# First modulation by column groups on TensorE, keys and values slice by slice behind it

## The chip, the cores and the metric

The kernel runs on all eight NeuronCores of one Trainium2 chip. Each core computes 128 rows of the output (its own token tile) and for them goes through keys, values and recurrence of the whole sequence of 1024 tokens. The metric is the device time in microseconds of the slowest core. The engines of a core have these short names in the profile: PE is TensorE, PEld its weight loads, DVE VectorE, ACT ScalarE, POOL GpSimd, SP the engine that issues all DMAs here (SPq its queue).

## The reference, cut to what matters

All of it is float32, with x of 1024 by 1024 and w_ada of 1024 by 6144.

```python
mod = (c_act @ w_ada[layer] + b_ada[layer])[:, None, :]     # c_act = silu(c), one row of 1024
sh1, sc1, g1, sh2, sc2, g2 = jnp.split(mod, 6, axis=-1)
h = rmsnorm(x, norm1_w[layer]) * (1.0 + sc1) + sh1
proj = h @ w_in[layer]
cq, k, v, ki, wi, rq, rf, ri, rg, gates = jnp.split(proj, IN_POINTS, axis=-1)
cq = rmsnorm(cq, q_norm_w[layer])
q, qi = cq @ w_uq, cq @ w_uq_idx
# index scores = sum over 8 heads of relu(qi . ki) * wi; the 256 best keys of each query are kept
attn = dsa_attention(q, k, v, qi, ki, wi, rel_bias)
# ... HGRN2 recurrence over rq, rf, ri, rg, lb_logits; gates; residual; FFN; final norm
```

The change concerns sh1 and sc1 (the first 2048 columns of w_ada), the norm and transposition of x, and the projections cq, wi, ki, k and v.

## The kernel before, in words

Every engine has one program written out by hand, executed in order, and waits on semaphores. A matrix product in near-float32 precision is made as `product` (L868 to L870): each operand is split into a rounded part `hi` (ACT, L443 for weights, L663 for h) and a rest `lo` (POOL or DVE, L451 for weights; DVE L1280 or POOL L540 for h), and three matmuls add hi·hi, hi·lo and lo·hi.

**The start.** SP loads x (eight tiles of 512 KB), small vectors, then the first two parts of w_ada as eight chunks `ada1`, each of 128 rows by 2048 columns (1 MB, 8 KB runs), then `first` (the weights of cq, wi, ki; 1.6 MB), `kv` (1 MB), `uq` (1 MB), the level masks, a reload of the bias rows and lb_logits. ACT squares x tile by tile (L645), ACT and DVE form rstd, DVE scales x (L1259), PE transposes it in 16 groups of four tiles (L863) and ACT copies each group from PSUM (L652). DVE multiplies each ada1 chunk by c and adds it up over the eight chunks (L1266, L1269). Only when all eight are in, 16 matmuls with a column of ones (L896) sum over the partitions and DVE forms `mod` (L1271, L1272).

**First slices.** h is made in eight slices k of 128 features by 1024 tokens: DVE modulates (L1283), ACT rounds (L663), DVE or POOL takes the rest (L1280, L540). PE multiplies a slice with its `first` weights (9 matmuls). After all eight slices PE goes through the eight slices once more for keys and values (12 matmuls each); between them it turns the bias rows (L922, four times, ACT copies each at L657), transposes the normed cq (L947) and multiplies it with uq (L955, L960).

**After it.** Index logits of eight heads (the 64-row products from 112.4 us on), ReLU on ACT (L690), the weighted sum on DVE (L1336), then a 32-round binary search for the 256th score (L1355), alone on DVE for some 90 us, while PE projects rf and ri, in the same program order behind the logits. DVE's order ahead of the logits: bias copies aside it is cqT (L1301), the three operations on lb_logits (L1305 to L1307), then the rest of qi (L1309), on which PE's first index logit waits.

Of the kernel before, what the change touches and what calls it, by code (L numbers as in the profile page):

```python
# [23 lines left out]
I32 = mybir.dt.int32  # L24
# [27 lines left out]
W_FIRST = LORA + NIH + P  # L52
NONCAUSAL = -3.0e38
# [12 lines left out]
def emit(nc, ctx, T):  # L66
# [76 lines left out]
    junk, qiT_hi, qiT_lo = at(O_VV, D), at_r(O_VV, 4, P), at_r(O_VV + 512, 4, P)  # L143
    brow, flip, vrows, cqn = at(O_VV + 1024, 384)[0:NH, :], at(O_VV + 1536, P), at(O_VV + 1664, P), at(O_VV + 1792, LORA)
    acc_e, acc_l = at(O_ACC, 2 * D), at(O_ACC, 4 * D)
# [48 lines left out]
    const_loaded = sem("const_loaded")  # L194
    valid_loaded = sem("valid_loaded")
    brow_stored = sem("brow_stored")
    mask_loaded = sem("mask_loaded")
    bias_loaded = sem("bias_loaded")
    lb_loaded = sem("lb_loaded")
    grow_loaded = sem("grow_loaded")  # L200
    bias_added = sem("bias_added")
    own_loaded = sem("own_loaded")
    fin_loaded = sem("fin_loaded")
    out_stored = sem("out_stored")
# [3 lines left out]
    xn_ready = sem("xn_ready")  # L208
# [11 lines left out]
    bias_ready = sem("bias_ready")  # L220
# [42 lines left out]
    bias_full = sem("bias_full")  # L263
# [16 lines left out]
    rt_full = sem("rt_full")  # L280
    mt_full = sem("mt_full")
    ht_full = sem("ht_full")
# [51 lines left out]
    offsets = {"A0": O_ADA, "A1": O_ADA + SLOT, "A2": O_SPLIT, "A3": O_SPLIT + SLOT, "R0": O_RAW, "R1": O_RAW + SLOT}  # L334
    offsets.update({f"B{i}": O_HI + SLOT * i for i in range(6)})
    full_of = {s: i for i, s in enumerate(offsets)}
    slot_full = [sem(f"slot_full{i}") for i in range(len(offsets))]
    fills, tenant = [0] * len(offsets), {}
    chunks, pieces = {}, []
    FIRST_RING = [O_SPLIT + PIECE * i for i in range(4)]  # L340
    SECOND_RING = [O_LO + 4 * PIECE + PIECE * i for i in range(4)] + [O_VV + PIECE * i for i in range(4)]
    split_tenant, splits, rests = {}, 0, {"dve": 0, "pool": 0}

    def chunk(name, slot, dims, src, cuts=None, ring=None, rest_by=(), summed=None):

        nonlocal splits
        slot_of = full_of[slot]
        fills[slot_of] += 1
# [23 lines left out]
    for k in range(KD):  # L372
        chunk(("ada1", k), f"A{k % 4}", (1, 2 * D), rows_of(w_ada, k, 1, 0, 2 * D), summed=(ada_summed, k + 1))
    for q in range(2):
        chunk(("first", q), f"R{q}", (4, W_FIRST), rows_of(T["w_first"], 4 * q, 4, 0, W_FIRST), [2 * W_FIRST] * 2, FIRST_RING, ("pool",))
    chunk("kv", "A0", (KD, 2 * P), rows_of(w_in, 0, KD, C_K, 2 * P), [PIECE] * 2, FIRST_RING, ("pool",))
    chunk("uq", "A1", (4, 512), T["w_both_uq"].rearrange("(k p) c -> p k c", p=P), [SLOT])
# [11 lines left out]
    for k in range(ADA_EVEN):  # L389
        ada_chunk(k, 0, "A0", (ada_summed, KD + k + 1))  # L390
# [30 lines left out]
    H_LO_POOL = (3, 6)  # L421
# [34 lines left out]
    def _(sp):  # L456
        def load(*names):
            for name in names:
                c = chunks[name]
                if c["before"]:  # L460
                    reader, value = c["before"]
                    sp.wait_ge(reader, value)
                sp.dma_start(c["dst"], c["src"]).then_inc(slot_full[c["slot"]], 16)
# [10 lines left out]
        sp.dma_start(rb_sb[:, :], T["rel_bias"]).then_inc(const_loaded, 16)  # L474
        sp.dma_start(bk_sb, T["bucket_steps"]).then_inc(const_loaded, 16)
        load_x(range(3, NT))
        load(*[("ada1", k) for k in range(5)])
        sp.dma_start(valid[:, :], T["tile_valid"]).then_inc(valid_loaded, 16)
        sp.wait_ge(brow_ready, 1)
        sp.dma_start(bias_d, brow).then_inc(brow_stored, 16)  # L480
        load(("ada1", 5), ("ada1", 6), ("ada1", 7), ("first", 0), ("first", 1), "kv", "uq")
        sp.dma_start(mask_wide.bitcast(I32), T["level_masks"].rearrange("p (u t) -> p u t", u=8)).then_inc(mask_loaded, 16)

        sp.wait_ge(brow_stored, 16)
        sp.dma_start(bias_rev, bass.AP(bias_d.tensor, 0, [[1, P], [384, NH], [1, 256]])).then_inc(bias_loaded, 16)
        sp.wait_ge(tr_full, 16)
        sp.dma_start(lbr, T["lb_logits"].rearrange("(o l) c -> o l c", o=1).broadcast_to([P, 2, RW])).then_inc(lb_loaded, 16)
        load(("rf", 0), ("rf", 1), *[("ada2", n) for n in (0, 1, 2, 3, 4)], ("ri", 0), *[("ada2", n) for n in (5, 6, 7)], ("ri", 1),
# [9 lines left out]
        for i, part in enumerate((2, 5)):  # L498
            sp.dma_start(gate_bias[i], T["b_ada"][:, part * D:(part + 1) * D]).then_inc(grow_loaded, 16)
        sp.dma_start(x_own, x_d[OWN]).then_inc(own_loaded, 16)  # L500
        load(*[name for name, _, _ in last[6:14]])
        sp.wait_ge(cols2_full, 1)
        sp.dma_start(fin_row, T["final_norm_w"].rearrange("(o d) -> o d", o=1).broadcast_to([P, D])).then_inc(fin_loaded, 16)
        load(*[name for name, _, _ in last[14:]])
        for hf in range(2):
            cols = slice(hf * HALF, (hf + 1) * HALF)
            sp.wait_ge(y_ready, hf + 1)
            sp.dma_start(T["out"][:, cols], tmp[:, cols]).then_inc(out_stored, 16)
        sp.wait_ge(out_stored, 32)

    @block.gpsimd
    def _(pool):
# [11 lines left out]
        pool.memset(flip, 0.0)  # L524
        link(pool.memset(cmask[:, :], 0.0))
# [9 lines left out]
        for e in range(4):  # L535
            split_lo(pool, "pool", e)
            if e in (1, 2):
                k = H_LO_POOL[e - 1]
# [14 lines left out]
        for name, sums in (("kv", ()), (("rf", 0), ()), (("rf", 1), (1,)), (("ri", 0), (2,))):  # L553
# [62 lines left out]
        pool.wait_ge(ada_summed, KD + ADA_EVEN)  # L616
# [5 lines left out]
        pool.wait_ge(grow_loaded, 32)  # L622
# [8 lines left out]
    def _(act):  # L631
# [11 lines left out]
        for t in range(NT):  # L643
            act.wait_ge(x_loaded[t // 2], 32)
            link(act.activation(junk, x_tok[:, t, :], ACT.Square, accum_out=ss[:, t:t + 1]))  # L645
            if t % 4 == 3:
                act.wait_ge(mean_ready, t // 4 + 1)
                act.activation(rstd[:, 8 + t - 3:8 + t + 1], ss[:, 8 + t - 3:8 + t + 1], ACT.Sqrt).then_inc(root_ready, 1)
        for g in range(16):
# [3 lines left out]
        act.wait_ge(ada_summed, KD)  # L653

        def bias_copy(j):
            act.wait_ge(bias_full, j + 1)
            act.activation(bias8[:, 2 * j:2 * j + 2, :], bank[7].rearrange("p (h j) -> p h j", h=2), ACT.Copy).then_inc(bias_ready, 1)  # L657

        for e in range(4):
            split_hi(act, e)  # L660
            for k in (2 * e, 2 * e + 1):
                act.wait_ge(h_ready, k + 1)
                act.activation(h_hi[:, k, :], h_raw[:, k, :], ACT.Copy).then_inc(h_hi_ready, 1)  # L663
        for e in chunks["kv"]["pieces"]:
            split_hi(act, e)

        act.wait_ge(ring_used, used(("first", 1)))
        act.activation(cqn, bank[6][:, 0:LORA], ACT.Square, accum_out=ss[:, 16:17]).then_inc(cqsq_done, 1)
        act.wait_ge(mean_ready, 3)
        act.activation(rstd[:, 16:17], ss[:, 17:18], ACT.Sqrt).then_inc(root_ready, 1)  # L670
        act.wait_ge(cq_rstd, 1)
        act.activation(cqn, bank[6][:, 0:LORA], ACT.Copy, scale=rstd[:, 17:18]).then_inc(cqn_ready, 1)
        for hf in range(2):
            act.activation(kiT_hi[:, hf * HALF:(hf + 1) * HALF], bank[4 + hf], ACT.Copy).then_inc(kit_ready, 1)
        for j in range(4):
            bias_copy(j)
# [4 lines left out]
        act.wait_ge(ring_used, used("kv"))  # L681
# [11 lines left out]
        act.wait_ge(lb_loaded, 16)  # L693
# [71 lines left out]
        def recurrence_out(part):  # L765
# [9 lines left out]
            else:  # L775
                act.wait_ge(rt_full, 1)
# [28 lines left out]
        for x in range(2):  # L805
            act.wait_ge(mt_full, x + 1)
# [53 lines left out]
    def _(pe):  # L860
# [18 lines left out]
        pe.wait_ge(vec_loaded, 16 * 6)  # L879
        pe.transpose(bank[7][:, 0:V_END], vrows[0:V_END, :], ident[0:V_END, 0:V_END]).then_inc(vt_full, 1)  # L880
        pe.wait_ge(const_loaded, 32)
        pe.matmul(bank[6][0:NH, 0:384], rb_sb[:, :], bk_sb, start=True, stop=True).then_inc(brow_full, 1)
        for g in range(16):
            hf, k = divmod(g, KD)
            pe.wait_ge(xn_ready, 4 * hf + 4)
            if g == 8:
                pe.wait_ge(ada_summed, KD - 2)
            if g >= 4:
                pe.wait_ge(turned, g - 3)
            turn4(bank[g % 4], [x_tok[:, 4 * hf + t, k * P:(k + 1) * P] for t in range(4)]).then_inc(tr_full, 1)  # L890

        pe.wait_ge(consts_ready, 1)
        pe.wait_ge(vcol_ready, 1)
        pe.wait_ge(ada_summed, KD)
        for i in range(16):
            last = pe.matmul(bank[7][:, i:i + 1], acc_e[:, i * P:(i + 1) * P], ones[:, 0:1], start=True, stop=True)  # L896
        last.then_inc(cols_full, 1)


        own = slice(OWN * P, SEQ)  # L900
        pe.wait_ge(brow_ready, 1)
        for k in range(KD):
            e = k // 2
            hi, lo = use(e, 2, W_FIRST)
            pe.wait_ge(h_lo_pool if k in H_LO_POOL else h_lo_dve, H_LO_RANK[k])
            q, first, end = k % 2, k == 0, k == KD - 1
            split = LORA + NIH
# [6 lines left out]

        def turn_bias(j):

            if j:
                pe.wait_ge(bias_ready, j)
            else:
                pe.wait_ge(bias_loaded, 16)  # L920
                pe.wait_ge(mod_ready, 1)
            pe.matmul(bank[7], flip, bias_rev[:, 2 * j:2 * j + 2, :], start=True, stop=True).then_inc(bias_full, 1)  # L922

        turn_bias(0)


        def keys_values(ks):
            for k in ks:
                e = chunks["kv"]["pieces"][k // 4]
# [701 lines left out]
```

## Time and profile before

| what | value |
| --- | --- |
| median of 3 runs | 513.35 us (509.26 to 513.36) |
| the profiled execution, its own time | 513.3 us |
| its span, slowest core (7) | 511.6 us |
| spans of all cores | 500.8 to 511.6 us |
| busy: PE, DVE, ACT, POOL | 81%, 71%, 50%, 45% |
| mean granted clock, core 7 | 0.930 |
| HBM read | 96.08 MB, 189 GB/s over the span |

The profile is of core 7. Busy shares are averages over stages with different limits, so the chain of waits (the work that ended last, followed back step by step) has to be read for the stage in question. Some 1.7 us of the profiled time lie outside its span.

### The profile page before, as it was taken

What the parts mean: (1) busy time and instruction counts of PE and PEld (TensorE: products, weight loads), DVE (VectorE), ACT (ScalarE), POOL (GpSimd) and SP (SyncE); (2) the same over time, 40 slices, a digit from 0 to 9 for tenths busy, and PEclk for the clock granted to TensorE, in tenths of its full rate; (3) what the DMA queues carried; (4) which work ended last, traced back from release to release, by engine and by line L of the source; (5) the groups of instructions that cost most, each with busy time, mean ns of one, the idle gap of its engine ahead of it and who ended that gap; (6) DMA issues with size and microseconds to landing.
All of it is one profiled execution on the core that took longest, in us unless ns stands there. A gap on an engine that the chain in (4) does not pass through costs nothing.

```text
span 511.6 us, 5284 instructions; the slowest of 8 cores (500.8 to 511.6 us)
## 1 busy us (share of the span) xinstructions
PE 416.7 (81%) x1973; PEld 332.0 (65%) x1973; DVE 365.2 (71%) x439; ACT 254.5 (50%) x330; POOL 229.8 (45%) x116
## 2 busy tenths in 40 slices
PE   1225669999999899868999994979859899999984
PEld 0125547788887688646656784868638688878753
DVE  0296692128899969999899557474795697797685
ACT  1924352028312431765554485442825576777681
POOL 1000274030307969993997175430721063344340
PEclk9986598999999999979999896989979799999998
DMA  8989942012049454274530679411618299999951
GB/s 220 335 275 302 253 146 83 0 50 115 1 166 322 147 187 164 69 261 164 183 147 1 255 228 334 170 42 53 204 73 309 72 321 317 342 331 334 343 221 41
DMA packets 23539, 96.95 MB, mean 190 GB/s; under 512 B 1893, under 2 KB 5080, under 8 KB 17370
## 3 DMA queue, kind: packets, MB, share of 16 engines
q1 hardware_dynamic: 23514, 96.62, 56.1%
q8 instruction: 15, 0.25, 0.2%
q14 instruction: 10, 0.08, 0.1%
HBM read 96.08 MB, written 0.54 MB: 189 GB/s over the span
## 4 chain that ended last, share of the span: by engine, by line
PE 36%; DVE 36%; DMA 10%; issue 8%; ACT 7%; POOL 1%; SPq 1%; DVEq 0%; ACTq 0%; POOLq 0%
PE pp L868 9%; PE pp L869 8%; PE pp L870 8%; DVE region L1355 7%; DVE rounded L451 6%; DMA region<-in_w_ada 4%; DVE region L1326 3%; PE pp L1121 3%; DMA region<-in_w_ffn_down 3%; DMA region<-in_w_gate_up 2%; PE pp L1129 2%; DVE region L1269 2%; DVE rounded L1280 2%; PE pp L1063 2%; ACT rounded L443 1%
## 5 line engine op out<-in xcount | busy, mean ns | idle before, releaser
L868 PE MATMUL pp<-rounded,rounded 128*128 128x512 f32 (+3 forms) x420 | 172.1, 413 | 30.2 <-POOL rounded L451 9.9
L451 POOL TENSOR_TENSOR rounded<-region,rounded 128x1024 fp32r<-128x1024 f32 (+2 forms) x39 | 100.3, 2583 | 169.5 <-ACT rounded L443 169.5
L869 PE MATMUL pp<-rounded,rounded 128*128 128x512 f32 (+3 forms) x420 | 163.7, 393 | 0.0
L870 PE MATMUL pp<-rounded,rounded 128*128 128x512 f32 (+3 forms) x420 | 163.3, 392 | 0.0
L443 ACT ACTIVATE rounded<-region 128x1024 fp32r<-128x1024 f32 (+2 forms) x124 | 119.8, 1016 | 66.5 <-DMA region<-in_w_in 36.7
L451 DVE TENSOR_TENSOR rounded<-region,rounded 128x1024 fp32r<-128x1024 f32 (+1 forms) x85 | 128.9, 1561 | 19.7 <-ACT rounded L443 19.4
L868 PEld LDWEIGHTS pp<-rounded,rounded 128*128 128x128 f32 (+1 forms) x420 | 80.8, 193 | 61.0 <-issue 22.9
L869 PEld LDWEIGHTS pp<-rounded,rounded 128*128 128x128 f32 (+1 forms) x420 | 81.1, 194 | 16.4 <-issue 2.2
L870 PEld LDWEIGHTS pp<-rounded,rounded 128*128 128x128 f32 (+1 forms) x420 | 80.9, 193 | 16.5
L546 POOL TENSOR_TENSOR region<-region 128x2048 f32<-128x2048 f32 x9 | 43.1, 4793 | 47.8 <-ACT region L704 34.2
L863 PE MATMUL pp<-ident,region 128*128 128x128 f32 x114 | 20.2, 344 | 30.4 <-issue 14.4
L1355 DVE TENSOR_SCALAR_CACHE_REDUCE region<-region,ss 128x1024 bf16<-128x1024 f32 x32 | 40.9, 1277 | 0.9
L863 PEld LDWEIGHTS pp<-ident,region 128*128 128x128 f32 x114 | 17.8, 181 | 34.3 <-issue 15.1
L704 ACT ACTIVATE region<-region,c_act 128x2048 f32<-128x2048 f32 x9 | 18.0, 1998 | 23.3 <-DMA region<-in_w_ada 23.3
L1121 PE MATMUL pp<-region 128*128 128x128 f32 x128 | 19.4, 315 | 11.3 <-DVE region L1451 11.3
L1121 PEld LDWEIGHTS pp<-region 128*128 128x128 f32 x128 | 18.1, 225 | 13.9 <-DVE region L1451 13.4
L1326 DVE SCALAR_TENSOR_TENSOR region<-region,c_act 128x2048 f32<-128x2048 f32 x5 | 16.7, 3338 | 3.8 <-DMA region<-in_w_ada 3.6
L758 ACT ACTIVATE region<-region,cmask 128x1024 f32<-128x1024 f32 x8 | 9.2, 1148 | 19.8 <-DVE cmask L1460 19.8
L1269 DVE SCALAR_TENSOR_TENSOR region<-region,c_act 128x2048 f32<-128x2048 f32 x7 | 16.5, 2351 | 3.6 <-DMA region<-in_w_ada 3.1
L532 POOL TENSOR_SCALAR penalty<-valid 128x8 f32<-128x8 f32 x1 | 2.0, 2029 | 34.3 <-DMA valid<-in_tile_valid 34.3
L1129 PE MATMUL pp<-region 128*64 128x128 f32 x128 | 16.5, 287 | 0.9 <-DVE region L1467 0.9
L1467 DVE COPY region<-pp 128x512 f32<-128x512 f32 x8 | 5.5, 692 | 16.0 <-PE pp L1121 16.0
(216 smaller groups left out, 515.1 us busy)
## 6 DMA issues: line engine op xcount, KB each, us to landing
region<-in_w_ada SPq DMA_DIRECT2D x24, 1024.0 KB, 8.7
region<-in_w_in SPq DMA_DIRECT2D x17, 1024.0 KB, 6.0
region<-in_w_gate_up SPq DMA_DIRECT2D x16, 1024.0 KB, 7.2
region<-in_w_ffn_down SPq DMA_DIRECT2D x11, 1024.0 KB, 11.2
region<-in_w_gate_up SPq DMA_DIRECT2D x8, 768.0 KB, 8.7
region<-in_x SPq DMA_DIRECT2D x9, 512.0 KB, 7.5
region<-in_w_out SPq DMA_DIRECT2D x4, 1024.0 KB, 12.7
region<-in_w_branch_rec SPq DMA_DIRECT2D x2, 1024.0 KB, 7.8
```

The source lines that it names most:

```text
L443: act.activation(p["hi"], p["raw"], ACT.Copy).then_inc(hi_ready, 1)
L451: engine.tensor_tensor(p["lo"], p["raw"], p["hi"].bitcast(F32), ALU.subtract).then_inc(lo_dve if name == "dve" else lo_pool, 1)
L546: pool.tensor_tensor(acc, acc, chunks[("ada2", 2 * k + part)]["dst"][:, 0, :], ALU.add).then_inc(ada_pool, 1)
L863: last = pe.transpose(dst[:, c * P:(c + 1) * P], a, ident[:, :])
L868: pe.matmul(out, ah, bh, start=start, stop=False)
L869: pe.matmul(out, ah, bl, start=False, stop=False)
L870: return pe.matmul(out, al, bh, start=False, stop=stop)
L1121: last = pe.matmul(bank[4 + x][:, c * P:(c + 1) * P], wide[h % 2][:, (4 * x + c) * P:(4 * x + c + 1) * P], diag[h % 2], start=True, stop=True)
L1129: last = pe.matmul(bank[7][HD * g:HD * (g + 1), r * P:(r + 1) * P], v_tok[:, c, HD * g:HD * (g + 1)], pT[h % 2][:, c, :], start=c == 0, st ...
L1269: dve.scalar_tensor_tensor(acc_e, c["dst"][:, 0, :], c_act[:, k:k + 1], acc_e, ALU.mult, ALU.add).then_inc(ada_summed, 1)
L1326: dve.scalar_tensor_tensor(acc_l[:, 0:2 * D], c["dst"][:, 0, :], c_act[:, k:k + 1], acc_l[:, 0:2 * D], ALU.mult, ALU.add).then_inc(ada_sum ...
L1355: link(dve.tensor_scalar(chosen[r % 2], score, bound.bitcast(F32), None, ALU.is_ge, ALU.add, accum_out=count))
```

## The change

What it does:

1. w_ada's first 2048 columns come in four column groups g of 256 shift and 256 scale columns instead of eight row chunks. Each group is two chunks of 512 rows; each chunk is two DMAs of 1 KB runs. `first` and `kv` come in four pairs of slices, each behind its group.
2. The sum over rows is made on PE: c stands in column 0 of a zeroed 32-column block (`c32`), and eight float32 matmuls of 512 columns a group write to four 32-partition strips of PSUM bank 7. ACT copies the bank (`keep_rows`), four one-column matmuls (`turn_rows`) sum the strips. DVE's L1266 and L1269 go.
3. x is no longer scaled on DVE: PE multiplies it with a diagonal of rstd (`x_diag`), a float32 matmul in place of a transpose. Every second tile's square goes to DVE.
4. PE alternates first_slice and keys_values; POOL takes the rests of h slices 1, 3 and 5; ACT and PE handle the bias rows behind or among these.
5. lb_logits is loaded when uq has been used, since uq now lies in x's region where lb_logits goes; the level masks' copy (L1288) moves behind cqT on DVE. Several semaphores are merged.

The diff, cut to its core (the rest is renamed semaphores):

```diff
+    for g in range(GROUPS):                       # GROUPS = 4
+        for half in range(2):
+            src = w_ada[half * HALF:(half + 1) * HALF, 0:2 * D].rearrange("(k p) (two c) -> p k two c", p=P, two=2)
+            chunk(("ada1", 2 * g + half), ("R0", "R1", "A2", "A3")[(2 * g + half) % 4], (4, 2, 2 * P), [src[:, :, two, g * 2 * P:(g + 1) * 2 * P] for two in range(2)],
+                  summed=(vec_mult, 2 * g + half + 1))
+        chunk(("first", g), f"F{g % 3}", (2, W_FIRST), ..., [2 * W_FIRST], PAIR_RING, ("pool",))
+        chunk(("kv", g), f"K{g % 3}", (2, 2 * P), ..., [4 * P], PAIR_RING, ("pool",))
+    chunk("uq", "X", (4, 512), ...)               # offsets["X"] = O_X + 5120
 # SP
+        load(("ada1", 0), ("ada1", 1), ("first", 0), ("kv", 0), ("ada1", 2), ("ada1", 3), ("first", 1), ("kv", 1))
         sp.wait_ge(brow_ready, 1)
+        sp.dma_start(bias_d, brow).then_inc(stored, 16)
+        load(("ada1", 4), ("ada1", 5), ("ada1", 6), ("ada1", 7), ("first", 2), ("kv", 2), ("first", 3), ("kv", 3))
 ...
+        load("uq")
+        sp.dma_start(mask_wide.bitcast(I32), ...).then_inc(lb_loaded, 16)
+        load(("rf", 0))
+        sp.wait_ge(ring_used, used("uq"))
         sp.dma_start(lbr, ...).then_inc(lb_loaded, 16)
 # POOL
+        for e in range(2 * GROUPS):
+            if e in H_LO_PLACE:                   # {3: 1, 5: 3, 7: 5}
+                k = H_LO_PLACE[e]
                 pool.wait_ge(h_hi_ready, k + 1)
                 pool.tensor_tensor(h_lo[:, k, :], ...).then_inc(h_lo_pool, 1)
+            split_lo(pool, "pool", e)
 # ACT
+        def keep_rows(g):
+            act.wait_ge(vec_mult, 2 * g + 2)
+            act.activation(acc_e[g % 2], bank[7]..., ACT.Copy).then_inc(rows_kept, 1)
+        square(0); square(2); root(0); keep_turned(0); square(4); keep_turned(1); square(6); keep_turned(2); root(1)
+        for g in range(3, 14):
+            keep_turned(g)
+        keep_rows(0); split_hi(act, 0); keep_turned(14); split_hi(act, 1); keep_turned(15)
+        for k in range(KD):
+            if k % 2 and k < KD - 1:
+                keep_rows(k // 2 + 1)
+            act.wait_ge(h_ready, k + 1)
+            act.activation(h_hi[:, k, :], h_raw[:, k, :], ACT.Copy).then_inc(h_hi_ready, 1)
+            if k < 2 * GROUPS - 2:
+                split_hi(act, k + 2)
+        keep_bias(0)
+        act.wait_ge(ring_used, used(("kv", GROUPS - 1)))
         act.activation(cqn, bank[6][:, 0:LORA], ACT.Square, ...)
+        keep_bias(1)        # then the root, keep_bias(2), cqn, keep_bias(3), kiT_hi
 # PE
+        def turn_x(g): ...  # pe.matmul(bank[g % 4][...], x_tok[...], x_diag[...]) for four tiles
+        def rows_sum(g):
+            if g:
+                pe.wait_ge(mod_ready, g)
+            for half in range(2):
+                c = chunks[("ada1", 2 * g + half)]
+                pe.wait_ge(slot_full[c["slot"]], c["full"])
+                for i in range(4):
+                    last = pe.matmul(bank[7][32 * i:32 * i + 32, :], c32[:, 4 * half + i, :], c["dst"][:, i, :, :]..., start=half == 0, stop=half == 1)
+                last.then_inc(vec_mult, 1)
+        for g in range(14):
+            turn_x(g)
+        rows_sum(0); turn_x(14); turn_x(15); turn_rows(0)
+        for g in range(GROUPS):
+            first_slice(2 * g)
+            keys_values(2 * g)
+            if g + 1 < GROUPS:
+                rows_sum(g + 1)
+            first_slice(2 * g + 1)
+            if g + 1 < GROUPS:
+                turn_rows(g + 1)
+            else:
+                turn_bias(0)
+            keys_values(2 * g + 1)
+        for j in range(1, 4):
+            turn_bias(j)
+        pe.wait_ge(bias_ready, 4)
         # then the transposes of cqn, both uq products, the index logits
 # DVE
+        def modulated(g):
+            dve.wait_ge(cols_full, g + 1)
+            ...                                   # three small operations on mod, then h_raw of slices 2g and 2g+1
+        for g in range(GROUPS):
+            modulated(g); h_rest(2 * g); h_rest(2 * g + 1)
 ...
+        dve.wait_ge(lb_loaded, 32)                # behind cqT
+        dve.tensor_copy(lvl_mask[:, :, :], mask_wide.bitcast(I32)).then_inc(mask_ready, 1)
         ...                                       # the three operations on lb_logits
         dve.wait_ge(qi_ready, 1)
         dve.tensor_tensor(qiT_lo, ...).then_inc(qi_lo_ready, 1)
```

## Rows read from the trace of the kernel before

**Rows 1.** The page's chain that ended last: shares by engine.
```profile
PE 36%; DVE 36%; DMA 10%; issue 8%; ACT 7%; POOL 1%; SPq 1%; DVEq 0%; ACTq 0%; POOLq 0%
```

**Rows 2.** The chain in order of time: start us, us, what.
```profile
36.78 10.26 DMA region<-in_w_ada
...
49.55 5.37 PE pp L896 x32
...
72.14 2.94 POOL rounded L540
...
112.43 0.43 PE pp L868
...
137.31 1.28 DVE region L1355
```

**Rows 3.** The same chain, from mod to the first slice of h.
```profile
54.94 0.18 DVE mod L1271
...
55.35 0.82 DVE region L1283
...
56.20 1.07 ACT rounded L663
...
57.29 1.23 DVE rounded L1280
```

**Rows 4.** Timeline: start us, us, engine, line; first turns, first product, cq's square.
```profile
23.15 5.78 PE L863 MATMUL pp<-ident,region 128*128 128x128 f32 x32 [9.92 <-DVE region L1259]
...
58.66 0.56 PE L868 MATMUL pp<-rounded,rounded 128*128 128x264 f32 x1 [3.76 <-DVE rounded L1280]
...
83.28 0.38 ACT L668 ACTIVATE region<-pp 128x256 f32<-128x256 f32 x1 [7.46 <-PE pp L870]
```

**Rows 5.** Chain pieces that give a price on PE.
```profile
83.24 0.86 PE pp L922 x2
...
84.33 0.23 PE pp L869
...
100.69 1.78 PE pp L955 x16
...
315.04 3.78 PE pp L1121 x16
...
348.11 3.64 PE pp L1129 x32
...
392.12 3.46 PE pp L1181 x32
```

**Rows 6.** Stretches: us, busy of PE, PEld, DVE, ACT, POOL, PEclk, DMA share, GB/s.
```profile
53.00:54.00 1.00, 1.00 (x6) 1.00 (x6) 0.00 (x0) 0.00 (x0) 0.07 (x1) 0.50 0.93 240
66.10:67.00 0.90, 0.00 (x0) 0.03 (x1) 0.90 (x1) 0.00 (x0) 0.90 (x2) 1.00 0.75 294
74.20:77.90 3.70, 0.06 (x1) 0.00 (x0) 3.70 (x2) 1.61 (x2) 3.70 (x3) 1.00 0.00 0
78.70:81.10 2.40, 2.40 (x8) 1.92 (x7) 0.00 (x0) 0.00 (x0) 2.40 (x2) 0.50 0.00 0
```

**Rows 7.** Groups by line from 0 to 120 us: count, busy us, mean ns, idle before.
```profile
L657 ACT ACTIVATE bias<-pp 128x512 f32<-128x512 f32 x4 | 2.4, 602 | 7.4 <-PE pp L922 7.4
L1288 DVE CAST lvl_mask<-region 128x1024 uint8<-128x1024 int32 x1 | 2.3, 2318 | 0.0
L882 PE MATMUL pp<-region 32*8 32x384 f32 x2 | 1.4, 823 | 0.0
L1306 DVE TENSOR_TENSOR region<-region 128x512 f32<-128x512 f32 x1 | 0.7, 692 | 0.0
L645 ACT ACTIVATE region<-region 128x1024 f32<-128x1024 f32 x8 | 8.4, 1053 | 0.2
```

**Rows 8.** DMA issues: KB and median us from issue to landing.
```profile
region<-in_final_norm_w SPq DMA_DIRECT2D x1, 512.0 KB, 5.1
region<-in_lb_logits SPq DMA_DIRECT2D x1, 512.0 KB, 17.2
```

More of the change, by code:

```diff
@@ L524, in _ @@
         pool.memset(flip, 0.0)
+        pool.memset(c32, 0.0)
         link(pool.memset(cmask[:, :], 0.0))
@@ L642, in _, with square, root, keep_turned @@
         act.activation(brow, bank[6][0:NH, 0:384], ACT.Copy).then_inc(brow_ready, 1)
-        for t in range(NT):
+        def square(t):
             act.wait_ge(x_loaded[t // 2], 32)
[L645 to L649, printed above, removed]
+            if t:
+                act.wait_ge(sq_act, t // 2)
+            act.activation(junk, x_tok[:, t, :], ACT.Square, accum_out=ss[:, t:t + 1]).then_inc(sq_act, 1)
+        def root(hf):
+            act.wait_ge(mean_ready, hf + 1)
+            act.activation(rstd[:, 8 + 4 * hf:12 + 4 * hf], ss[:, 8 + 4 * hf:12 + 4 * hf], ACT.Sqrt).then_inc(root_ready, 1)
+        def keep_turned(g):
             hf, k = divmod(g, KD)
@@ new lines, in _ @@
+        square(0)
+        square(2)
+        root(0)
+        keep_turned(0)
+        square(4)
+        keep_turned(1)
+        square(6)
+        keep_turned(2)
+        root(1)
+        for g in range(3, 14):
+            keep_turned(g)
+        keep_rows(0)
+        split_hi(act, 0)
+        keep_turned(14)
+        split_hi(act, 1)
+        keep_turned(15)
+        for k in range(KD):
[5 more added lines that the diff above has]
+                split_hi(act, k + 2)
@@ L888, in _ @@
             if g >= 4:
                 pe.wait_ge(turned, g - 3)
[L890 to L897, printed above, removed]
+            for t in range(4):
+                last = pe.matmul(bank[g % 4][:, t * P:(t + 1) * P], x_tok[:, 4 * hf + t, k * P:(k + 1) * P], x_diag[:, 4 * hf + t, :], start=True, stop=True)
@@ new lines, in turn_x @@
+            last.then_inc(tr_full, 1)
+        def rows_sum(g):
[5 more added lines that the diff above has]
+                for i in range(4):
+                    last = pe.matmul(bank[7][32 * i:32 * i + 32, :], c32[:, 4 * half + i, :], c["dst"][:, i, :, :].rearrange("p two c -> p (two c)"), start=half == 0, stop=half == 1)
+                last.then_inc(vec_mult, 1)
@@ L900, in _, with turn_rows @@
+        def turn_rows(g):
+            pe.wait_ge(rows_kept, g + 1)
+            for two in range(2):
+                for q in range(2):
+                    i = 2 * g + q + KD * two
+                    last = pe.matmul(bank[7][:, i:i + 1], acc_e[g % 2][:, two, q * P:(q + 1) * P], ones[:, 0:1], start=True, stop=True)
+            last.then_inc(cols_full, 1)
         own = slice(OWN * P, SEQ)
[L901 to L904, printed above, removed]
+        split = LORA + NIH
@@ L911, in _, with keys_values @@
                 last = product(bank[4 + hf], hi[:, q, split:], lo[:, q, split:], h_hi[:, k, cols], h_lo[:, k, cols], first, end)
+            if q:
+                last.then_inc(ring_used, 1)
+        def keys_values(k):
+            g, q = divmod(k, 2)
+            hi, lo = use(2 * g + 1, 2, 2 * P)
+            for part in range(2):
+                c = slice(part * P, (part + 1) * P)
+                for hf in range(2):
+                    cols = slice(hf * HALF, (hf + 1) * HALF)
+                    last = product(bank[2 * part + hf], hi[:, q, c], lo[:, q, c], h_hi[:, k, cols], h_lo[:, k, cols], k == 0, k == KD - 1)
             if q:
@@ L948, in _ @@
         last.then_inc(cqt_full, 1)
-        keys_values((4,))
         pe.wait_ge(slot_full[chunks["uq"]["slot"]], chunks["uq"]["full"])
@@ L956, in _ @@
         last.then_inc(qi_full, 1)
-        keys_values(range(5, KD))
         for m in range(4):
```

243 lines of the change are left out of this document (116 added, 127 removed).

## The prediction, made before the changed kernel was run

> **What bounds the kernel now.** I read the page's chain shares first: PE and DVE carry 36% of the span each and DMA 10% [rows 1], so no one engine is the bound of the whole and the stage has to be read for itself. The chain in order of time then splits the touched stretch. Up to 47 us it hangs on the loads of w_ada (the last chunk lands at 47.0); the column sums follow on PE from 49.6 for 5.4 us [rows 2]; then mod, one modulation, one rounding and one rest until PE's first product at 58.7 [rows 3, 4]. From there to 77.9 the chain is DVE and POOL making slices (a POOL rest takes 2.9 us), and from 77.9 on PE is never idle until the first index logit at 112.4. From that logit to the search at 137.3 the chain is not touched [rows 2]. The search (to 227 us) and the projections of rf and ri stand behind the logits in the same program orders, and their w_ada loads are released by the search's own sums, so I take everything behind 112.4 as moving rigidly. The question is when the first index logit starts.
>
> **1. Up to the first product.** ACT has two squares of 1.05 us ahead of the first root instead of four [rows 7], and four small diagonal operations replace four scalings: turning starts at about 19 instead of 23.15 [rows 4]. A turned tile is now a float32 product in two instructions. Sixteen such take 1.78 us at full clock, 3.78 at half [rows 5], so a turn of four tiles costs 0.9 or 1.9 us, sixteen turns 14.3 us or more. PE is slow at that point: 384 columns took 0.8 us an instruction at 12 us, against 0.43 for 512 columns later [rows 7, 5]. Two turns at half clock bring me to 22.8; the roots of the second half, with ACT's copies and squares now mixed, hold turn 8 to about 28.7; turn 13 ends at 34. Group 0 of w_ada is there: x and it are 6.3 MB, at the 240 GB/s of a stretch of 1 KB runs [rows 6] 26 us, plus 2 at the start. Now rows_sum(0).
>
> **Price of rows_sum.** Eight float32 products of 512 columns. One takes 0.86 us for its two instructions [rows 5]: 6.9 us one after the other is the upper end, 1.7 us with four strips at once the lower. The nearest row with a narrow stationary operand, 64 columns, shows no gain (32 instructions in 3.64 us, 0.114 each, against 0.111 for 128 columns) [rows 5], but those all go to one strip. The two instructions of one product go to the same strip and must follow each other; if order is kept, the second of a strip can run beside the first of the next, so 8 x 0.43 + 0.43 = 3.9 us. I take that. [...]
>
> So rows_sum(0) ends at 38, turns 14 and 15 at 39.8, turn_rows(0) at 40.7 (eight instructions of the kind that takes 3.46 us for 32, 0.9 us [rows 5]). From the column sums' end to the first product it was 3.75 us (54.9 to 58.7) [rows 3, 4]; one small operation more and POOL's splits beside DVE make 4.8. First product at 45.5: **13.2 us gained**.
>
> **2. The loop.** PE's work: a product of 512 columns is 0.23 us [rows 5], so first_slice (3 short at 0.12, 6 long at 0.23) is 1.8 us, keys_values 12 x 0.23 = 2.75: 4.55 us a slice, 36.4 for eight. In between 3 rows sums of 3.9 (11.7), 3 turn_rows of 0.9 (2.7), one bias product of 0.86. That is 51.7 us, if nothing waits.
>
> **Odd slices wait.** ACT's order is keep_rows(g+1), then the rounding of slice 2g+1; and keep_rows waits for rows_sum(g+1), which PE does only behind slice 2g. PE's next instruction is first_slice(2g+1), which needs that rounding and then POOL's rest. So with rows_sum's end PE stands still for 0.6 (a copy of 512 columns [rows 7]) + 1.07 (rounding [rows 3]) + 2.94 (POOL [rows 2]) and some 0.2 of signals: **4.8 us, three times**, 14.4. Queued behind keep_rows on ACT are only weights that are needed later.
>
> **Even slices wait.** turn_rows(g+1) stands between first_slice and keys_values. From its end, mod, modulation, rounding, DVE's rest take 4.2 us (the 3.75 above plus 0.2 for the operation and 0.2 because h of both slices goes first); keys_values covers 2.75. **1.5 us, three times**, 4.5.
>
> **The clock.** PE idle from 74.2 to 77.9 was followed by half clock from before 78.7 to after 81.1; idle of 0.9 us at 66.1 was not [rows 6]. That fall made about eight products of 0.43 out of 0.23, 1.6 us. Four idles of this kind come (before the first product, three odd slices). I take two falls, 3.3 us; the ends are none and four.
>
> Loop: 51.7 + 14.4 + 4.5 + 3.3 = 73.9, to 119.4 us.
>
> **3. From keys_values(7) to the first index logit.** Before, cq's square began before keys and values, and all of it was hidden under them. Now ACT's square waits for the last one. In order: square 0.6, copy of bias rows 0.6, root 0.2, copy 0.6, cqn 0.45, copy 0.6, two copies of ki 1.1 [rows 4, 7]; PE's three bias products of 0.86 alternate with the copies (each waits for the copy before), so ki is copied 6.1 us after the loop. DVE takes its two rests (1.3), then cqT (0.5): 7.5. The two uq products, 1.78 each [rows 5]: 11.1 us.
>
> **The lb_logits load.** SP now waits for the second uq product before it issues this load, and on DVE the wait for it stands ahead of qi's rest, on which the first index logit waits. A row-broadcast load of the same size lands 5.1 us after issue, the one of lb_logits among other loads took 17.2 [rows 8]; behind it only rf's second chunk is queued, so I take 5.1. Then the level masks' copy 2.3, three operations of 0.69, qi's rest 0.7 [rows 7]. 11.1 + 0.1 + 5.1 + 2.3 + 2.0 + 0.7 = **21.3 us**, of which 9.5 are this wait and its work.
>
> **Sum.** First index logit at 119.4 + 21.3 = 140.7 against 112.4: +28.3. The profiled execution took 513.3 us (its span 511.6), the median is 513.35, so both give 541.6; I say **541 us**. Costed at nothing: valid's earlier load and c32's 128-row memset (POOL idle), merged semaphores at the end (the loads waited for together are issued together), level masks' removal from behind the slices (counted in the tail), later groups of w_ada: groups 2 and 3 need slots free after rows_sum(0) and (1), 2.1 MB each, 9 us at 240 GB/s [rows 6], and are wanted some 25 and 40 us after.
>
> **Rivals.**
> - *Strips one after another (the change doesn't do what it says)*: four sums at 6.9, 12 us more, 553. For it: the narrow stationary row. Against: nothing here. 0.20.
> - *Strips all at once, clock kept*: four sums at 1.7 and no fall, 541.6 - 8.8 - 3.3 = 529.5. [...] 0.25.
> - *Loads late*: 1 KB runs with all cores' traffic hold a sum of rows or the lb_logits load lands as late as before (17.2, +12 us). It decides only if loads stay crowded at 130 us, where before there was little traffic. About 550. 0.06.
> - *Not slower*: ACT reaches the rounding of odd slices early and lb_logits is there in time, so waits cost nothing. It would need keep_rows to be over before PE is through slice 2g, and the load not to be behind uq. Then 45.5 + 51.7 + 11.8 = 109.0 against 112.4, 510 us, and with strips at once 501 to 504. For it: PE has little else to lose and the load bound of 47 us does go. Against: both orders are written in the diff. It would decide where the waits sum to under 3 us. 0.04.
>
> My forecast 0.45. The range: 529.5 less the unsettled front (turns, signals) gives 522; 553 with two more clock falls 556. **522 to 557** leaves out less than two in ten. Faster by over 1% 0.03, within 1% 0.03, slower 0.94; 1% is about what a measurement of this kernel can tell.
>
> **What would show it.** First turn near 19, first product near 45; in the loop, PE idle about 4.8 us before first_slice 1, 3 and 5, released by POOL's rest, and 1.5 us before 2, 4, 6; last keys_values near 119; DVE idle until lb_logits lands, with PE idle for some 10 us ahead of the first index logit near 141; search start near 166. Wrong would be: rows sums far from 3.9 us; a granted clock of 0.5 through much of the loop; an odd slice whose rounding comes ahead of keep_rows; or a search that starts late while the end does not move with it.

## The result, and the profile after

The changed kernel takes 543.31 us (median; 541.7 to 544.21) against 513.25 us before: 1.059 of it, 95% interval 1.055 to 1.064. The forecast was 541 us, range 522 to 557. It held, but several of its terms were off and made up for each other, so that the sum came within 2.5 us is luck; the experiments below tell the terms apart. In some executions the cores of a die show a lower granted clock and the time is some per cent longer; the ratios and intervals compare only executions without this, while the medians take in all.

The page's lines of the changed kernel that answer to [rows 1], with the engines' busy time and the granted clock in 40 slices of the span:

```profile
span 538.6 us, 5569 instructions; the slowest of 8 cores (532.1 to 539.1 us)
PE 444.2 (82%) x2101; PEld 351.2 (65%) x2101; DVE 349.1 (65%) x450; ACT 252.3 (47%) x328; POOL 231.6 (43%) x120
PEclk9997678696599998999889999797996999999998
PE 40%; DVE 33%; DMA 11%; issue 7%; ACT 6%; POOL 2%; SPq 1%; DVEq 0%; ACTq 0%; POOLq 0%
```

DVE is busy for 16 us less than before, PE for 28 more: its work for w_ada has gone to PE, and PE's granted clock dips again and again in slices 4 to 11. The chain of waits of the changed kernel (start us, us, what), core 5, from the first turn to the search:

```profile
18.98 15.59 PE pp L933 x112
34.58 1.85 PE pp L943 x16
36.43 1.98 PE pp L933 x16
38.41 0.80 PE pp L951 x8
...
44.10 0.56 PE pp L913
...
51.02 1.90 PE pp L943 x16
52.94 0.60 ACT region L681
53.54 0.95 ACT rounded L707
54.56 2.35 POOL rounded L560
57.05 0.56 PE pp L913
...
125.11 3.75 PE pp L1024 x16
128.87 2.75 PE pp L1028 x16
131.63 7.01 DMA region<-in_lb_logits
...
141.95 0.79 PE pp L913
...
170.29 1.30 DVE region L1429 x2
```

The first product stands at 44.1 where it stood at 58.7 [rows 4]; the load of w_ada is off the chain. From 51.0 on one sees an odd slice's wait whole: rows_sum (L943), ACT's copy, the rounding of the slice, POOL's rest, PE. At the end the two uq products take 3.75 and 2.75 us (granted clock 0.50 and 0.66), SP's load of lb_logits follows, and the first index logit comes at 141.95 instead of 112.43 [rows 2].

The search begins at 136.1 us before and 166.7 us after, as a mean over the eight cores. What lies behind it did not change. In this table (means over cores, from each kernel's profiled execution) the stretch from there to the end of the span stays within 368 to 372 us through eleven kernels:

| kernel | first product | search starts | span | behind it |
| --- | --- | --- | --- | --- |
| before | 57.1 | 136.1 | 506.4 | 370.3 |
| after | 42.9 | 166.7 | 535.5 | 368.8 |
| e1 | 42.6 | 154.5 | 526.6 | 372.1 |
| e2 | 42.4 | 153.3 | 524.1 | 370.8 |
| e3 | 42.6 | 141.9 | 509.6 | 367.7 |
| e4 | 42.9 | 156.8 | 525.5 | 368.7 |
| e5 | 47.9 | 183.5 | 553.0 | 369.5 |
| e6 | 42.6 | 132.3 | 503.1 | 370.8 |
| e8 | 42.3 | 124.3 | 496.4 | 372.1 |
| e9 | 39.8 | 120.6 | 491.1 | 370.5 |
| e10 | 39.2 | 121.5 | 493.0 | 371.5 |

So what a kernel wins or loses ahead of the search is what it wins or loses in time, to some 2 us, and the start of the search is the finer measure of an edit.

### The profile page after: what moved, and what is told of

Same layout as the page of the kernel before. It is cut to its first block, busy times and chain, and to the rows that moved or that the text cites. A ratio compares the mean times of both kernels' runs of the same rounds, so it can differ in the third digit from the quotient of the medians.

```text
span 538.6 us, 5569 instructions; the slowest of 8 cores (532.1 to 539.1 us)
## 1 busy us (share of the span) xinstructions
PE 444.2 (82%) x2101; PEld 351.2 (65%) x2101; DVE 349.1 (65%) x450; ACT 252.3 (47%) x328; POOL 231.6 (43%) x120
## 4 chain that ended last, share of the span: by engine, by line
PE 40%; DVE 33%; DMA 11%; issue 7%; ACT 6%; POOL 2%; SPq 1%; DVEq 0%; ACTq 0%; POOLq 0%
PE pp L913 8%; DVE rounded L465 8%; PE pp L914 7%; PE pp L915 7%; DVE region L1429 6%; DMA region<-in_w_ffn_down 4%; DVE region L1400 3%; PE pp L933 3%; DMA region<-in_w_ada 3%; PE pp L1189 3%; PE pp L1197 2%; DMA region<-in_w_gate_up 2%; PE pp L943 1%; ACT rounded L457 1%; POOL rounded L560 1%
## 5 line engine op out<-in xcount | busy, mean ns | idle before, releaser
L913 PE MATMUL pp<-rounded,rounded 128*128 128x512 f32 (+3 forms) x420 | 176.7, 424 | 46.4 <-POOL rounded L560 12.5
L465 POOL TENSOR_TENSOR rounded<-region,rounded 128x1024 fp32r<-128x1024 f32 (+3 forms) x41 | 101.5, 2484 | 210.2 <-ACT rounded L457 210.2
L914 PE MATMUL pp<-rounded,rounded 128*128 128x512 f32 (+3 forms) x420 | 168.4, 404 | 0.0
L915 PE MATMUL pp<-rounded,rounded 128*128 128x512 f32 (+3 forms) x420 | 168.1, 403 | 0.0
L465 DVE TENSOR_TENSOR rounded<-region,rounded 128x1024 fp32r<-128x1024 f32 (+1 forms) x85 | 134.5, 1631 | 14.3 <-ACT rounded L457 14.1
L913 PEld LDWEIGHTS pp<-rounded,rounded 128*128 128x128 f32 (+1 forms) x420 | 84.0, 201 | 78.6 <-issue 32.5
L915 PEld LDWEIGHTS pp<-rounded,rounded 128*128 128x128 f32 (+1 forms) x420 | 83.8, 200 | 17.7
L914 PEld LDWEIGHTS pp<-rounded,rounded 128*128 128x128 f32 (+1 forms) x420 | 84.4, 202 | 16.6 <-issue 1.4
L1189 PE MATMUL pp<-region 128*128 128x128 f32 x128 | 19.7, 317 | 10.2 <-DVE region L1525 10.2
L1189 PEld LDWEIGHTS pp<-region 128*128 128x128 f32 x128 | 18.2, 226 | 12.8 <-DVE region L1525 12.3
L933 PEld LDWEIGHTS pp<-region 128*128 128x128 f32 x128 | 17.3, 223 | 7.7 <-DVE region L1337 6.8
L933 PE MATMUL pp<-region 128*128 128x128 f32 x128 | 17.7, 308 | 5.5 <-DVE region L1337 5.5
L707 ACT ACTIVATE rounded<-region 128x1024 fp32r<-128x1024 f32 x8 | 8.3, 1052 | 27.6 <-DVE region L1356 27.6
L1400 DVE SCALAR_TENSOR_TENSOR region<-region,c_act 128x2048 f32<-128x2048 f32 x5 | 17.8, 3567 | 3.9 <-DMA region<-in_w_ada 3.8
L560 POOL TENSOR_TENSOR rounded<-region,rounded 128x1024 fp32r<-128x1024 f32 x3 | 7.0, 2340 | 21.7 <-ACT rounded L707 21.7
## 6 DMA issues: line engine op xcount, KB each, us to landing
region<-in_w_out SPq DMA_DIRECT2D x4, 1024.0 KB, 13.2
```

Source lines behind the costliest of these rows:

```text
L465: engine.tensor_tensor(p["lo"], p["raw"], p["hi"].bitcast(F32), ALU.subtract).then_inc(lo_dve if name == "dve" else lo_pool, 1)
L913: pe.matmul(out, ah, bh, start=start, stop=False)
L914: pe.matmul(out, ah, bl, start=False, stop=False)
L915: return pe.matmul(out, al, bh, start=False, stop=stop)
L933: last = pe.matmul(bank[g % 4][:, t * P:(t + 1) * P], x_tok[:, 4 * hf + t, k * P:(k + 1) * P], x_diag[:, 4 * hf + t, :], start=True, stop= ...
L1189: last = pe.matmul(bank[4 + x][:, c * P:(c + 1) * P], wide[h % 2][:, (4 * x + c) * P:(4 * x + c + 1) * P], diag[h % 2], start=True, stop=True)
```

## The experiments

The ratios are to the kernel before, run on the same chip. Its median was 511.7 us beside e1 to e4, 512.4 beside e5 to e9, and 517.2 beside e10.

**e1, lb_logits ahead of uq.**

```diff
-    offsets["X"] = O_X + 5120
+    offsets["X"] = O_X + 2048
-        load(("rf", 0))
-        sp.wait_ge(ring_used, used("uq"))
         sp.dma_start(lbr, ...).then_inc(lb_loaded, 16)
+        load(("rf", 0))
```

> Changed kernel with uq placed over another part of x, so that lb_logits can be loaded ahead of uq's use, with the level masks. Theory A (the first index logit waits for the load that waits for uq): DVE has the masks' copy and the lb_logits operations done under the first uq product, the idle of 10.3 us ahead of the first logit goes, and the logits that ran at half clock after it gain up to 3 us: 543 to 530-533 us. Rival B (qi's rest waits for ACT and DVE in any case): DVE's 4.3 us of copies and operations now lie between cqT and qi's rest, the gain is under 5 us, 538-541.

Measured: 533.6 us, ratio 1.042 (1.036 to 1.047), 9 to 10 us less than the changed kernel. DVE's timeline (core 3) has the masks' copy and the three operations done long before qi's rest (L1382), which now waits for ACT and the uq product alone:

```profile
124.43 0.68 DVE L1376 CAST lvl_mask<-region 128x1024 uint8<-128x1024 int32 x1
125.03 0.69 DVE L1378 TENSOR_TENSOR region<-region 128x512 f32<-128x512 f32 x1
...
129.09 0.69 DVE L1382 TENSOR_TENSOR rounded<-pp,rounded 128x512 fp32r<-128x512 f32 x1 [2.04 <-ACT rounded L723]
```

The first logit runs at 131.1 and the products there take 0.39 us instead of 0.62 (granted clock 1.00 from 131.1 to 137.0 us, where the changed kernel has 0.50 from 141.95 to 150); the search starts 12.2 us earlier. Theory A stands: the load behind uq is the cause, worth 9 to 10 us in time and 12.2 us at the search.

**e2, odd slices rounded ahead of keep_rows.**

```diff
         for k in range(KD):
-            if k % 2 and k < KD - 1:
-                keep_rows(k // 2 + 1)
             act.wait_ge(h_ready, k + 1)
             act.activation(h_hi[:, k, :], ...)
             if k < 2 * GROUPS - 2:
                 split_hi(act, k + 2)
+            if k % 2 and k < KD - 1:
+                keep_rows(k // 2 + 1)
```

> Changed kernel with one edit on ACT: an odd slice of h is rounded ahead of keep_rows, not behind it. Theory A (PE's idle of 4.2 us ahead of slices 1, 3 and 5 is ACT's order, and the half clock behind each is its result): the three idles go (12.5 us), and the loop's products at 0.43 turn to 0.23 (up to 7 us more): 543 to 523-531 us. Rival B (the next wait takes over: the even slices' chain from turn_rows through DVE, or POOL's rest): gain under 6 us, 537-541. Rival C (the clock stays low for another reason): about 531, with the granted clock of the loop still near 0.7.

Measured: 531.0 us, ratio 1.038 (1.032 to 1.044), 11 to 12 us less; the search starts 13.4 us earlier. The waits of 4.17 us ahead of slices 1 and 5 are gone; ahead of slice 3 there is a new one (6.8 us on core 4), which e3 shows too. It is why the gain stays at the small end of theory A. The time is also the one that rival C named, and the clock tells the two apart: from 42 to 105 us the granted clock is 0.86 to 0.92 on the eight cores, where the changed kernel has 0.75 to 0.77 from 43 to 116, and on core 4 it is 1.00 from 50 to 60 us and from 80 to 110. It is low there only behind the first product's wait (0.83 from 43 to 50 us) and the new one (0.52 from 70 to 80). Rival C falls.

**e3, both.** 

> Both edits, lb_logits early and odd slices rounded ahead of keep_rows. Theory A: the two gains add up, 25 to 32 us, 511-518 us, about the kernel before. If the gains overlap or a shared cause stands behind them (the clock), the sum is short by 5 us or more.

Measured: 517.1 us, ratio 1.011 (1.005 to 1.017). The search starts 24.8 us earlier, against 12.2 + 13.4 = 25.6 for the two alone: the gains add. The even slices' wait shows up, 0.9 us, with a granted clock of 1.00 from 50.0 to 57.4 us, and slice 3 waits in PE's and ACT's timelines (core 2):

```profile
72.47 0.56 PE L912 MATMUL pp<-rounded,rounded 128*128 128x264 f32 x1 [7.50 <-POOL rounded L559]
67.25 0.86 ACT L457 ACTIVATE rounded<-region 128x784 fp32r<-128x784 f32 x1 [10.31 <-DMA region<-in_w_first]
68.01 1.04 ACT L704 ACTIVATE rounded<-region 128x1024 fp32r<-128x1024 f32 x1
```

ACT stands 10.3 us for `first` weights, with slice 3's rounding (L704) queued behind. SP has those weights behind w_ada's fourth group, whose slots come free only with rows_sum(1). In the changed kernel everything was slow enough to hide this: ACT waited 1.4 us for them.

**e4, PE kept busy in the odd slices' waits.**

```diff
                 rows_sum(g + 1)
+                pe.wait_ge(rows_kept, g + 2)
+                for _ in range(3):
+                    pe.matmul(bank[7][:, 16:496], ident[:, :], x_tok[:, 0, 0:480], start=True, stop=True)
             first_slice(2 * g + 1)
```

> Changed kernel with work added for PE: in each of the three waits ahead of slices 1, 3 and 5, once the rows are kept, three float32 products of 480 columns into unused columns of bank 7 (0.8 us each at full clock, 1.6 at half). They give no result. Theory A's part on the clock (the idle causes the half clock behind it): the products behind the wait run at 0.23 instead of 0.43, 1.5 to 2 us gained in each of three, 537-540 us, though PE does more. Rival (half clock comes from something else, or the dummies run past the wait): no gain or up to 4 us slower, 543-547.

Measured: 533.1 us, ratio 1.040 (1.034 to 1.046): 10 us less with 8 us of work added, twice what I expected. The stretches of one group each, first of the changed kernel (core 5: products, wait, products), then of e4 (core 3: one whole group); the columns are as in [rows 6]:

```profile
57.05:71.30 14.25, 14.25 (x52) 11.61 (x53) 3.15 (x6) 1.92 (x2) 2.96 (x2) 0.69 0.75 213
71.30:77.40 6.10, 1.93 (x18) 0.45 (x17) 0.00 (x0) 2.06 (x3) 2.50 (x2) 0.90 1.02 151
77.40:91.70 14.30, 14.30 (x54) 11.64 (x55) 3.15 (x6) 1.81 (x2) 3.24 (x2) 0.69 0.54 187
```

```profile
55.00:72.40 17.40, 15.03 (x72) 9.71 (x72) 3.15 (x6) 3.98 (x5) 5.40 (x4) 1.00 0.95 232
```

A group took 20.35 us and takes 17.4, though first_slice waits for POOL as before: the granted clock is 1.00 over the whole group, where the changed kernel has 0.69 over the products behind a wait. So PE standing idle ahead of an odd slice is what lets the clock fall there, and the products behind the wait pay. How long an idle may be was not varied, and e5 shows that its length alone does not say how deep the loss is.

**e5, one strip instead of four.**

```diff
-pe.matmul(bank[7][32 * i:32 * i + 32, :], c32[...], ..., start=half == 0, stop=half == 1)
+pe.matmul(bank[7][0:32, :], c32[...], ..., start=half == 0 and i == 0, stop=half == 1 and i == 3)
```

with `keep_rows` and `turn_rows` over 32 partitions.

> Changed kernel with the rows summed in one strip of 32 partitions instead of four: the same 32 float32 products, all accumulated in partitions 0 to 31, one-column products over 32 partitions. The trace of the changed kernel has 1.9 us for a sum of rows, where one strip after another costs 8 x 0.86 = 6.9 us. Theory A (the strips do run at the same time): each sum grows by 5.0 us, all four lie on the path, 543 to 558-563 us. Rival (they did not overlap and the product itself is cheap with 32 columns): no change, 542-545.

Measured: 560.9 us, ratio 1.095 (1.092 to 1.099), 17 to 18 us more. The chain of waits has each of the four sums at 7 us (core 7), where it was 1.85 to 1.90:

```profile
33.65 6.98 PE pp L943 x16
55.94 7.00 PE pp L943 x16
```

And the timeline of the changed kernel has four instructions within 0.64 us, where the median of one is 0.59:

```profile
50.95 0.64 PE L943 MATMUL pp<-region 128*32 128x512 f32 x4
```

The four strips do run at once, 3.7 times as fast as one after another.

Four times 5.1 us would be 20.4, but the search starts only 16.8 us later. e5 still waits 4.13 us ahead of each odd slice, against 4.17 in the changed kernel, and yet its granted clock from 46 to 130 us is 0.88 to 0.91 on seven cores and 0.78 on the eighth; the changed kernel has 0.75 to 0.77 over its loop. The same idle behind a sum of 7 us of back-to-back products cost less clock than behind one of 1.9 us. No run here shows why.

**e6, the third pair of weights loaded ahead of w_ada's fourth group** (on e3):

```diff
-        load(("ada1", 4), ("ada1", 5), ("ada1", 6), ("ada1", 7), ("first", 2), ("kv", 2), ("first", 3), ("kv", 3))
+        load(("ada1", 4), ("ada1", 5), ("first", 2), ("kv", 2), ("ada1", 6), ("ada1", 7), ("first", 3), ("kv", 3))
```

> e3 (lb_logits early, odd slices rounded ahead of keep_rows) with the third pair of first and kv weights loaded ahead of the fourth group of w_ada instead of behind it. In e3's trace ACT stands 10.3 us for these weights and PE 7.5 us ahead of slice 3, which was hidden by slower steps before. Theory A: that idle and the half clock behind it go, 517 to 507-511 us. Rival (total traffic decides, so another load is late instead): 515-518.

Measured: 509.4 us, ratio 0.995 (0.993 to 0.997), the search 9.6 us earlier than in e3. A group is now 13.2 us at a granted clock of 1.00:

```profile
56.50:69.70 13.20, 12.28 (x66) 8.66 (x66) 3.15 (x6) 3.87 (x6) 5.75 (x4) 1.00 0.97 225
```

**e8, cq's chain beside keys and values** (on e6):

```diff
+        first_slice(4); rows_sum(3); first_slice(5); turn_rows(3); keys_values(4)
+        turn_bias(0); first_slice(6); turn_bias(1); first_slice(7); turn_bias(2)
+        keys_values(5); turn_bias(3); keys_values(6)
         # the transposes of cqn
+        keys_values(7)
         # both uq products
```

and ACT squares cq after first_slice(7).

> e6 with PE's order at the end of the loop changed: slices 6 and 7 of first ahead of keys and values of slices 5 to 7, the four bias products among them, so that cq's chain on ACT and DVE runs beside keys and values as in the kernel before. Theory A (behind the loop PE idles on the chain and falls to half clock, some 17.7 us from the last keys_values to the end of uq, of which 3.6 + 3.4 us is work at full clock): 9 to 11 us less than e6, 497-501 us, faster than the kernel before. Rival (the chain takes as long among the products, since each bias copy is waited for): 3 us or less.

Measured: 502.9 us, ratio 0.982 (0.979 to 0.984). That is 6.5 us less than e6, the search 8.0 us earlier: under the 9 to 11 expected, well over the rival's 3. The uq products take 1.78 us each again (granted clock 1.00 over both, core 7). The 17.7 us of the expectation were counted from 113.9 us in the changed kernel, where the first bias product begins; keys_values(7) follows it and ends at 117.5, so 14.1 us were there to shorten to some 7.

**e9, the first sum of rows after turn 10** (on e8):

```diff
-        for g in range(14):
+        for g in range(10):
             turn_x(g)
         rows_sum(0)
-        turn_x(14); turn_x(15)
+        turn_x(10); turn_x(11)
         turn_rows(0)
+        for g in range(12, 16):
+            turn_x(g)
```

with ACT's copies in the same order.

> e8 with the first sum of rows made after turn 10 instead of turn 14 and its column products after turn 12, so that the chain of the first slice (mod, modulation, rounding, rest; PE idle for 4.9 us and at half clock behind it) runs beside the last turns. Theory A: 5 to 7 us less than e8, 491-495 us. Rival (group 0 of w_ada lands no earlier than the sum was made before, so the start is bound by loads): 2 us or less.

Measured: 499.3 us, ratio 0.974 (0.970 to 0.977); a second measurement of the same kernel beside e10 gave 0.974 (0.966 to 0.982). 

> The same kernel as e9, beside e10 on the same chip, and five rounds against the kernel before: 0.970 to 0.977 of it, 497-500 us. Theory and rival agree.

3.7 us less than e8, where 5 to 7 were expected. The wait ahead of the first product fell from 4.9 to 2.3 us, as PE's timeline (core 5) shows, and the first product takes 0.36 instead of 0.56 us (granted clock 1.00 from 40.2 to 44.9 us on core 5; on core 2 of the second profile of e9 it was 0.55 over the 3.8 us behind the same wait of 2.29):

```profile
18.56 11.06 PE L937 MATMUL pp<-region 128*128 128x128 f32 x80 [5.50 <-DVE region L1352]
40.21 0.36 PE L917 MATMUL pp<-rounded,rounded 128*128 128x264 f32 x1 [2.29 <-DVE rounded L1360]
```

The chain from mod to the first rest is still some 2 us longer than the four turns beside it.

**e10, transposes in place of the diagonal** (on e9):

```diff
-                dve.tensor_scalar(x_diag[:, t, :], ident[:, :], rstd[:, t:t + 1], None, ALU.mult)
+                dve.tensor_scalar(x_tok[:, t, :], x_tok[:, t, :], rstd[:, t:t + 1], None, ALU.mult)
-                last = pe.matmul(bank[g % 4][...], x_tok[...], x_diag[...], start=True, stop=True)
+                last = pe.transpose(bank[g % 4][...], x_tok[...], ident[:, :])
```

> e9 with part 3 of the change partly undone: DVE scales x again (0.75 us a tile, four of them ahead of the first turn, 2.7 us for 0.7) and PE transposes it instead of multiplying with the diagonal of rstd; the squares stay divided. Theory A (the turns are priced by PE: 10 groups at 0.99 us stand ahead of the first sum of rows and six more behind it): a turn then costs what ACT's copy costs, 0.6 to 0.7 us, so 4 to 5 us are won on 16 turns and 2 lost on scaling: 495 to 498 us against 499. Rival (ACT's copies, squares and roots set the pace of the turns anyway): 2 us slower, 500-502.

Measured: ratio 0.972 (0.964 to 0.980) beside e9's 0.974 (0.966 to 0.982). These intervals reach 4 us to each side and can't exclude the 1 to 4 us that I expected, nor the rival's loss. The start of the search is finer: 121.5 us, against 120.6 and 121.4 in the two profiles of e9. So neither is to be seen. On PE itself the transposes are cheaper: four turns take 1.94 us instead of 3.82 (core 2). But turning starts 1.3 us later (19.1 on core 2, against 17.8) and then stands for ACT's copies and for the second half of x, and what is won beside the chain of the first slice comes back as a longer wait ahead of the first product, 4.61 us instead of 2.29. The first product runs at 39.2 us against 39.8, with a granted clock of 0.50 over the 4.2 us behind it on core 2.

## Why the prediction was right, and where it was not

**The mechanism and the sign.** In-order queues decide, as forecast: PE stands ahead of first_slice 1, 3 and 5, released by POOL's rest, because ACT has keep_rows ahead of the rounding (e2 takes the wait away), and the first index logit stands for a load that waits for uq (e1). Turning both round gives back 24.8 us at the search. The rival "not slower" fell by the same runs: its two waits are real. The rival "strips one after another" fell by e5. "Strips all at once, clock kept" was half right: the strips came as it said, the clock did not, and its 529.5 us with it. "Loads late" did not come: PE waited for no load ahead of a sum of rows, and lb_logits landed in 7.0 us, not 17.2. Everything behind the logits' start moved nearly rigidly (the table).

**First product.** Forecast 45.5, measured 44.1 on core 5. Turning started at 18.98 (forecast 19) and turn 13 ended at 34.6 (34). The way there was not the forecast one: the granted clock was 1.00 from 18.98 to 34.5, so the two turns at half clock did not come, and a turn took 1.11 us on the mean instead of 0.9. The terms that a turn was priced from stand: the chain above has 112 instructions of 128 by 128 for the 56 products of 14 turns, two for each, and in the kernel before sixteen of this kind took 1.78 us at a granted clock of 1.00 (100.69 to 102.47 us) and 3.78 at 0.50 (315.04 to 318.80). The sum of rows took 1.85 us instead of 3.9, and the mod chain 4.9 us (4.8).

**Price of rows_sum: wrong.** I took 3.9 us, from an argument on the order of a product's two instructions; the trace shows 1.9, four strips at once, near the lower end that I had kept (1.7), and e5 shows that one strip would have cost the upper one, 7.0. Over four sums that is 8 us too much. One half of the argument is shown: to one strip the sixteen instructions go one after another, 0.44 us each (7.0 us, e5). The other, that only the second instruction of one strip runs beside the first of the next, no run shows, and so none shows the 3.9: four instructions lie within 0.64 us. Four times 0.43 us is 1.7, so all else in a sum of 1.9 costs 0.2 us.

**Odd slices.** Forecast 4.8 us of idle, measured 4.17 three times: POOL's rest took 2.35 us with DVE idle, not the 2.94 of [rows 2]. Over three that is 1.9 us too much.

**Even slices.** Forecast 1.5 us three times, measured none in the changed kernel: at a granted clock of 0.50 (101.1 to 106.6 us) turn_rows (1.5 us) and keys_values cover the chain. At 1.00 the wait is there, 0.9 us (e3, e6). 4.5 us too much.

**The clock: the largest miss.** I took two falls of 1.6 us from [rows 6]. In the changed kernel every wait was followed by one, four in all, and each lasted longer. The granted clock was 0.69 over both 14.3 us stretches shown above, 0.66 over the 6.9 us behind the first product, and 0.72 over the 16.1 us from 97.8 on. What the clock lacks of 1.00 times the length of the stretch is the time lost, an estimate of 2.3 + 4.4 + 4.4 + 4.5 = 15.6 us, against 3.3. e4 supports the size by taking most of it away: 2.9 us a group in spite of the even slices' wait that came back, 9.9 us at the search's start. The step that failed is the term "two falls, 3.3 us", in its count and in its size. Four falls of 1.6 us would have been 6.5; the other 9 us are their length. In the trace before, PE ran at half clock for 3.5 us behind an idle of 3.64 (granted clock 0.53 from 78.4 to 81.9 us); by the granted clock above it was 4.7 us behind the first product's wait here and about 9 us behind each odd slice's. Why one idle is followed by 3.5 us and another by 9 stays open, and e5 shows that it is not the idle's length alone.

**The tail.** Forecast 119.4 for the loop's end, measured 117.5; forecast 21.3 us from there to the first logit, measured 24.4. The chain to cqT took 7.6 (forecast 7.5, though the terms given for it, 6.1 + 1.3 + 0.5, add up to 7.9; in the trace they are 5.6, 1.3 and 0.5), the uq products 6.5 instead of 3.6 (granted clock 0.50 and 0.66), the load 7.0 instead of 5.2, and DVE's operations behind it 3.3 instead of 5.0, as the masks' copy took 0.69 us, with POOL idle, instead of 2.3 beside POOL. So the wait for lb_logits was sized about right, and the clock again was not counted. Behind it the first logits ran at a granted clock of 0.50 until 150 us (0.84 over the stretch to the search): 28.3 us from the first logit to the search, where it was 24.9 [rows 2]. That stretch I had called untouched.

**Loads.** "Costed at nothing" was right for the changed kernel and only for it: with the waits gone, the third pair of weights was late by 10.3 us (e3), and the order of loads was worth 9.6 us at the search (e6). The cover that I should have named was the slow loop itself.

In sum, on core 5: the sums of rows 8 us, odd slices 1.9 and even slices 4.5 were priced too dear, 14.4; the clock in the loop 12.3, the tail 3.1, the logits 3.4 and the turns 0.6 too cheap, 19.4. The search was forecast 28.3 us later and came 33 us later (core 5 against core 7 of the kernel before), 30.6 as a mean over cores.

**What stays open.** What holds e9's first product for the remaining 2.3 us was read from one timeline and not tested. Why the clock stayed low for 3.5 us behind one idle and for 9 behind others is not known. Whether DVE and POOL slow each other is open: the times differ with the other engine at work and idle (POOL's rest 2.94 and 2.35 us, the masks' copy 2.32 and 0.69), and no run varied this alone. e1 and e2 gained 2 to 3 us less in time than at the search; the stretch behind the search varies by as much from kernel to kernel.

## What to carry to other kernels

Work moved to an engine to overlap with a load has to be followed through every in-order queue that it enters: here TensorE did the new sum in 1.9 us, but ScalarE's copy of it stood ahead of the rounding that TensorE needed next, and one reused buffer put a load behind a consumer. The idea itself was good for 2.6% once the orders fitted (e9), and each repair uncovered the next wait, so look again after each. Idles of TensorE of some 4 us cost twice in this loop, once as idle and once in the clock behind them (0.69 to 0.72 over 14 to 16 us); the second part was the larger miss of the forecast, and one fall seen in a trace did not give its size.

## What the runs showed of the hardware that I had not expected

- Four float32 products with 32 stationary columns each, to four strips of PSUM partitions, run at the same time: 1.9 us for sixteen instructions of 512 columns, 7.0 us when all go to one strip (e5).
- A POOL subtraction of 128 by 1024 took 2.94 us in the kernel before, with DVE at work beside it, and 2.35 with DVE idle; a DVE copy from int32 to 8 bits took 2.32 us beside POOL and 0.69 with POOL idle.
- Behind each of three idles of 4.2 us TensorE's granted clock was 0.69 to 0.72 over the next 14 to 16 us; with useless products in the idles it was 1.00 (e4). Behind idles of 4.13 us that followed 7 us of dense products the loss was smaller (0.88 to 0.91 over the loop on seven of eight cores, e5).
- Four tiles of 128 by 128 took TensorE 0.95 us as float32 products with a diagonal and 0.49 us as float32 transposes; the start of the search did not move by it (e10).
